# Allocating one on-chip buffer of the feed-forward stage after the operand tiles instead of before them

### Which function is being tuned?

```python
def conv_ffn(h, conv_state, w_gate_up, conv_w, conv_b, w_down):
    t = h.shape[1]
    gate, up = jnp.split(jnp.einsum("bsd,df->bsf", h, w_gate_up), 2, axis=-1)
    ext = jnp.concatenate([conv_state.astype(gate.dtype), gate], axis=1)
    conv = conv_b
    for i in range(CONV_W):
        conv = conv + conv_w[i] * ext[:, i:i + t]
    y = jax.nn.silu(conv) * up
    return jnp.einsum("bsf,fd->bsd", y, w_down), ext[:, -(CONV_W - 1):]
```

### What does the change do?

The `gate` buffer of the ffn stage is allocated after the h and y operand tiles instead of before them. No instruction, wait, transfer or buffer size is changed.

```diff
     with ExitStack() as ctx:
         m = Memory(nc, ctx, "ffn", barrier=False)
-        gate = m.sbuf("gate", [P, H + BLOCK])
         h_hi, h_lo = ({n: kept.operand[n, part == "lo"] if n in CARRIED else m.sbuf(f"h_{part}_{n}", [P, HK, SUB], F32R)
                        for n in OPERANDS} for part in ("hi", "lo"))
         y_hi, y_lo = ({n: m.sbuf(f"y_{part}_{n}", [P, 2, SUB], F32R) for n in OPERANDS if (n, part) != ("A11", "lo")} for part in ("hi", "lo"))
         y_lo["A11"] = kept.y_lo
         acc, w, w_raw = kept.x1, kept.w, kept.w_raw
+        gate = m.sbuf("gate", [P, H + BLOCK])
         sum1 = m.sbuf("sum1", [P, SUB])
```

### What did one profiled run look like?

The page is one execution under the profiler, slowest core; times in us unless marked ns, Lnnn a source line. Parts: engine busy times, 40 slices in busy tenths (PEclk is TensorE's granted clock), DMA queues, the critical chain, the costliest instruction groups (busy, mean ns, idle before and its releaser), DMA issues. The chain is left out here.

```text
span 2563.1 us, 46395 instructions
## 1 busy us (share of the span) xinstructions
PE 2430.6 (95%) x15365; PEld 2319.6 (91%) x15365; DVE 1736.3 (68%) x3774; ACT 1166.3 (46%) x2658; POOL 1007.6 (39%) x1153
## 2 busy tenths in 40 slices
PE   6999999589999989997999999999999999999997
PEld 4888888489999979997899999989999999999997
DVE  7656666456766656677676666777666687666766
ACT  6233323377777753324444444543443454344433
POOL 2988888557878868851130000214000021000001
PEclk9999999789999999998999999999999999999999
DMA  8776766656666759888697666868767677666665
GB/s 258 219 220 208 220 212 200 157 142 160 187 168 168 191 155 340 292 298 287 240 310 225 215 217 214 287 236 303 246 214 219 216 264 275 212 210 221 217 208 186
DMA packets 318493, 577.88 MB, mean 225 GB/s; under 512 B 35490, under 2 KB 168082, under 8 KB 318178
## 3 DMA queue, kind: packets, MB, share of 16 engines
q1 hardware_dynamic: 274288, 423.85, 52.6%
q0 software_dynamic: 39728, 149.36, 18.2%
q10 hardware_dynamic: 4290, 2.31, 0.4%
HBM read 444.88 MB, written 132.10 MB: 225 GB/s over the span
## 5 line engine op out<-in xcount | busy, mean ns | idle before, releaser
L2170 PE MATMUL ffn_x<-carry_big 128*128 128x352 f32 x2508 | 457.1, 323 | 18.1 <-PEq L62 13.6
L2170 PEld LDWEIGHTS ffn_x<-carry_big 128*128 128x128 f32 x2508 | 409.5, 189 | 23.5 <-issue 20.6
L2170 PE MATMUL ffn_z<-ffn_h_hi_S,carry_big 128*128 128x352 f32 x1056 | 278.5, 326 | 12.6 <-DVE carry_big L2311 6.2
L316 PE MATMUL project_z<-project_w_hi,project_h_hi 128*128 128x512 f32 (+3 forms) x680 | 255.2, 375 | 20.0 <-DVE project_w_lo L489 15.9
L316 PE MATMUL project_z<-project_w_hi,project_h_lo 128*128 128x512 f32 (+3 forms) x680 | 251.7, 370 | 0.0
L316 PE MATMUL project_z<-project_w_lo,project_h_hi 128*128 128x512 f32 (+3 forms) x680 | 251.6, 370 | 0.0
L2071 POOL TENSOR_TENSOR carry_x<-carry_x,carry_work 128x352 f32<-128x352 f32 x48 | 52.2, 1087 | 505.3 <-DVE carry_work L2429 447.3
L2311 DVE TENSOR_TENSOR carry_big<-carry_w_raw,carry_big 128x512 fp32r<-128x512 f32 (+2 forms) x413 | 226.1, 555 | 0.6 <-ACT carry_big L2250 0.4
L2065 POOL DMA_DIRECT2D carry_work<-h_sums_scratch x8 | 4.4, 553 | 560.1 <-DVE ffn_y_lo_S L2333 555.6
L946 PE MATMUL attend_o<-attend_v,attend_prob_t 128*128 (+1 forms) x1680 | 213.8, 271 | 0.0
L946 PEld LDWEIGHTS attend_o<-attend_v,attend_prob_t 128*128 128x128 f32 x1680 | 211.8, 194 | 0.6
(11 more groups left out here) (259 smaller groups left out, 6532.4 us busy)
## 6 DMA issues: line engine op xcount, KB each, us to landing
carry_big<-t_gu_scratch SPq DMA_DIRECT2D x264, 512.0 KB, 4.1
carry_big<-t_dn_scratch SPq DMA_DIRECT2D x240, 256.0 KB, 3.4
carry_w_raw<-w_gu SPq DMA_DIRECT2D x198, 256.0 KB, 4.2
t_gu_scratch<-project_quads POOLq DMA_DIRECT2D x68, 512.0 KB, 4.5
carry_w_raw<-w_dn SPq DMA_DIRECT2D x180, 128.0 KB, 3.5
project_quads<-w_quads POOLq DMA_DIRECT2D x68, 256.0 KB, 4.3
carry_w_raw<-w_o SPq DMA_DIRECT2D x24, 512.0 KB, 5.7
t_dn_scratch<-attend_quads POOLq DMA_DIRECT2D x22, 512.0 KB, 4.4
```

The lines of the kernel that those rows point to most:

```text
L316: last = nc.tensor.matmul(z[c][0:w, 0:width], h[:, k, 0:w], ww[:, k, first:first + width], start=(k == 0 and h is hi and ww is w_hi), stop ...
L2170: mm = nc.tensor.matmul(bank[:, 0:SUB], weights(c)[:, wp, k, :], (hi, lo)[a][name][:, 1 if short else k, :], start=first and k == 0 and (w ...
```

### What were the times without the change?

| | |
|---|---|
| measured time | 2568.07 us (2564.94 to 2568.26) |
| the profiled execution | 2564.94 us, span 2563.1 us, granted clock 0.979 |
| TensorE matmul busy | 2430.6 us, 95% |
| TensorE weight load busy | 2319.6 us, 91% |
| VectorE busy | 1736.3 us, 68% |
| ScalarE busy | 1166.3 us, 46% |
| GpSimd busy | 1007.6 us, 39% |
| HBM traffic | 577.88 MB, 225 GB/s |

### What happened to the run time?

Change in run time: +0.65%.

| | before | after |
|---|---|---|
| measured time, median | 2568.16 us (2564.94 to 2571.61, 4 runs) | 2584.98 us (2583.81 to 2586.54, 4 runs) |
| ratio, 95% interval | | 1.0065 (1.0048 to 1.0083) |
| profiled execution: its span | 2563.1 us | 2586.5 us |
| matmul busy | 2430.6 us | 2447.7 us |
| VectorE, ScalarE, GpSimd busy | 1736.3, 1166.3, 1007.6 us | 1740.0, 1165.4, 1003.2 us |

The change made the kernel slower by 16.8 us.

What follows compares the result with a forecast made beforehand. The prediction took TensorE to bound the feed-forward stage, which runs to the end. Only addresses move and no term was left, 0 us on the path that sets the end, giving 2568 us, no change, range 2561 to 2576 us.

Steps and rivals of the forecast that it cites:

- the sum is what an address costs: Whole kernel: no instruction, wait, byte or buffer removed, only addresses moved, so the effect is whatever an operand's address costs; put at 0 us.
- the stage is bound by TensorE: Feed-forward stage, from near 1176 us to the end: TensorE busy 296.61 us of 300, longest waits on VectorE about 6 us each.
- writes: VectorE's subtraction into a y tile took 520 ns, into the carried buffer 519; gate keeps its alignment; no cost claimed.
- no term is left: Path that sets the end: moved operand addresses cost nothing, 0 us, so the time stays 2568 us.
- The 1.1%: Combine stage: 159.6 ns per matmul on its own operand buffer against 157.9 on the carried one, taken as near window-edge error.
- The named rival: Feed-forward stage: the 1.1% between combine windows is real, 10 us on 5808 matmuls, 2578 us; slower by over 0.2%, chance 0.13.

### Why was the prediction wrong?

- **The cause.** The change moved the start of the separate h and y operand tiles, which TensorE streams as moving operands, from a multiple of 64 bytes to 32 bytes past one, while the weights stayed at multiples of 64. The feed-forward matmuls then followed each other more slowly: 163.0 instead of 159.5 ns on h tiles. The kernel took 2584.98 us instead of 2568.16, ratio 1.0065 (1.0048 to 1.0083). With gate still behind the tiles but a 352-byte buffer put ahead of them, so that they start at a multiple of 64 again, the ratio to the kernel before is 1.0001 (0.9989 to 1.0013). With gate left ahead of them and the tiles made to start 32 past, it is 1.0053 (1.0034 to 1.0073). With only the h tiles off it is 1.0024 (1.0014 to 1.0034). The other compute engines are not behind it: where VectorE, ScalarE and GpSimd all stood idle, matmuls on high-part h tiles still followed each other at 163.5 ns after the change and at 159.1 before. That the placement of these tiles costs the time is shown by these runs; which property of the placement, and by what mechanism, is not (see the last point).
- **Right: nothing but addresses changes, so the sum is what an address costs.** The stream of instructions is the same, the granted clock is 0.98 in both profiles, and the reordered kernels give and take the loss by addresses alone.
- **Right: the stage is bound by TensorE, so what slows a matmul is paid in full.** TensorE is busy 297.33 us of 300 after the change, 296.61 before, and gets through 1829 matmuls instead of 1847.
- **Not shown to matter: writes.** The prediction took VectorE's equal times into an old y tile and into the carried buffer, 520 and 519 ns, as a sign that writes cost nothing at the new address; both start at multiples of 64, so they say nothing of it. VectorE's subtraction into the A tiles of y, which moved, takes 522 ns before and after. Into the S tiles it rose from 520 to 535, but with those tiles at a multiple of 64 again and the loss gone it takes 536. The kernel after, then the one with the tiles at a multiple of 64 again:

```profile
L2333 DVE TENSOR_TENSOR ffn_y_lo_S<-carry_work,ffn_y_hi_S 128x352 fp32r<-128x352 f32 x132 | 65.7, 535 | 3.6 <-ACT ffn_y_hi_S L2193 3.1
```

```profile
L2333 DVE TENSOR_TENSOR ffn_y_lo_S<-carry_work,ffn_y_hi_S 128x352 fp32r<-128x352 f32 x132 | 65.8, 536 | 3.9 <-ACT ffn_y_hi_S L2193 3.5
```

- **Wrong: "no term is left".** The prediction put the cost of the new address at nothing. It compared matmuls on the old h tiles with matmuls on the carried buffer, 322 ns each, as a sign that addresses do not matter. Both start at multiples of 64, so that comparison could not show what a start off one costs. The one place of the trace that could was the combine stage, whose own operand buffer starts at the very address the h tiles would get: 188 matmuls in 30 us there against 190 on the carried buffer. The prediction took those two matmuls for an artefact of the window. Two such windows are indeed weak evidence: another one of 30 us on the carried buffer (1032 to 1062 us) holds 187. But the same trace settles it from start to start: 161.1 ns on the stage's own buffer (702 intervals) against 159.3 on the carried one (382), and the changed kernel shows 161.1 and 159.3 again. The 1.1% was real. With all carried buffers, the weights among them, moved so that they too start 96 bytes past a multiple of 128, and the stage's own buffer left where it was, both take 159.2 ns. The other window on the carried buffer, kernel before:

```profile
1032.00:1062.00 30.00, 30.00 (x187) 1.00 0.83 278
```

- **The named rival had the mechanism but not the size.** It said that the 1.1% between the two combine windows is real, and priced it on the 5808 matmuls on moved tiles: 10 us, 2578 us. The matmuls of the down product did slow by 1.1% (1.7 of 160.8 ns), but those on h tiles slowed by 2.2% (3.5 of 159.5 ns), and the 2376 on carried operands, which did not move, slowed as well, by 1.8 ns, 4.3 us together. With only the h tiles off these take 160.5 ns, with none off but the tiles moved 159.9. Why matmuls whose operands and weights stayed in place pay too stays open.
- **Waits are a small part.** TensorE's wait for split weights grew from 6.2 to 11.2 us. With the tiles at a multiple of 64 again it is 10.4 us, in a kernel that is no slower than the one before, so it is no mark of the change.
- **Open.** What in the placement sets the price. It is not the moving operand's own start alone: the combine stage's buffer, at the same byte, lost its 1.8 ns when the weights moved. Nor does the distance between moving operand and weights explain everything: in the feed-forward stage of that same kernel carried operands and weights start alike, and those matmuls take 161.1 ns instead of 159.3. Sliding only the carried h tiles by 16, 32, 64 or 96 bytes gave ratios of 1.0014, 1.0011, 1.0019 and 1.0025 with overlapping intervals, less for 32 than 2376 matmuls at 3.5 ns would, and a price even for a multiple of 64; those runs also moved the weights by 256 bytes. The fast orders had the h tiles at 0 or 64 past a multiple of 128, the slow ones all at 96, so 32 past was never tried for them: "off a multiple of 64" is what separates the cases tried, not a proven rule. Which unit loses the cycles is not visible in the trace.

### What carries over to other kernels?

Moving an allocation can change the time of a kernel that TensorE bounds, with not one instruction changed: print the start addresses of the moving operands and of the weights they meet, and let a buffer whose size is an odd multiple of 32 bytes come behind them, or pair it with another such buffer. Then measure, as no rule of the offset came out here. When judging a price per matmul by two groups, make sure that the two differ in the property at issue, and hold a 1% difference against the thousands of matmuls it would touch before calling it noise; the mean time from start to start over hundreds of matmuls tells which it is, where the count in a short window cannot.

### What did the runs show of the hardware?

A float32 matmul of 352 columns whose high-part operand tile started 32 bytes past a multiple of 64 was recorded at 325 ns instead of 322, while those on low-part tiles at the same alignment went to 323 at most. As the low part is always the middle one of three passes, these runs do not tell whether the tile or the place among the passes makes the difference. Stationary operands 32 bytes off, with all carried buffers moved together, cost at most 0.29% by the interval's end (ratio 1.0013). In the combine stage that move took the price away from an operand buffer that had not moved: 159.2 ns from start to start instead of 161.1.

The Trainium skill, page "SBUF — State Buffer", section "Door 1: The DMA port swizzle", speaks of 16-byte lines, where consecutive accesses in the same line run at full bandwidth. All starts here, fast and slow, are multiples of 16 bytes and all operands are contiguous, so by that rule alone the two orders would take the same time; the measured ratio of 1.0065 says that something else in the placement counts as well.
